# A hybrid decoder trunk on one core: five convolution chunks on TensorE, a layer norm regrouped, gate sums widened, norm factors read from PSUM

### Which function is being tuned?

```python
def rmsnorm(x, g):
    return x * rsqrt(mean(x * x) + EPS) * g

def layernorm(x, g, b):
    xc = x - mean(x)
    return xc * rsqrt(mean(xc * xc) + EPS) * g + b

# layer 0: gates of the delta rule and log-forget sums of the forgetting attention
gc = cumsum(g)            # inside chunks
c  = cumsum(logf)         # over the whole prompt
o, s = gated_delta_rule(q, k, v, g, beta, s0)     # per chunk a triangular inverse, then a scan

# layer 1: Conformer module
u   = h @ w_pw1 + b_pw1
glu = u[..., :1024] * sigmoid(u[..., 1024:])
y   = causal_depthwise_conv(glu, w_dw)            # width 31, per channel
y   = silu(layernorm(y + b_dw, ln_g, ln_b))
out = y @ w_pw2

# every layer: cross-attention into 256 memory tokens, squared-ReLU MLP; at the end a last rmsnorm
```

### What does the change do?

The convolution of chunk 3 moves from VectorE to TensorE (ten halves, the last two into banks 0 and 1 again; GpSimd builds the fifth set of diagonals). VectorE convolves chunks 0 and 1 as before and then chunk 2 alone in two halves of 512. VectorE adds all chunks into one sum, and the mean takes three matmuls on it. The squares are summed over channels chunk by chunk on TensorE into one accumulation: chunks 0 to 4 singly, the last three after two VectorE additions. Norms 4, 5 and 9 read the spread factor in PSUM (banks 3 to 5) instead of a copy. The gate sums are four matmuls of 32 to 64 columns; the sums over earlier tiles are first made on VectorE. One filler matmul is added in steps 3 to 6 of the delta rule's last round.

```diff
...
+        FROM_PSUM = (4, 5, 9)
...
         def pe_norm(pe, n, width):
             if n == 5:
-                for c in range(1, KC):
-                    pe.wait_ge(nm_add, 8 * n + c)
-                    keep_busy(pe, 2)
+                pe_chunk_sums(pe)
             else:
                 keep_busy(pe, 6)
-            pe_sums(pe, n, width)
-            pe_spread(pe, n, width)
+                pe_sums(pe, n, width)
+            pe_spread_thirds(pe, n)
             if n != 9:
                 keep_busy(pe, 7)
...
+        def pe_chunk_sums(pe):
+
+            pe.wait_ge(nm_cp, 5)
+            for c in range(6):
+                if c < 5:
+                    pe.wait_ge(nm_sq, 40 + c + 1)
+                else:
+                    pe.wait_ge(nm_add, 48)
+                for j, (at_, cnt, skip, _) in enumerate(tiles_of(T)):
+                    ins = nc.tensor.matmul(ps[:, 6, j:j + 1], d_sq[:, c % 5, at_:at_ + P], ones[:, 0:1],
+                                           start=(c == 0 and j == 0), stop=(c == 5 and j == QT))
+                ins.then_inc(cm["summed"], 1) if c < 5 else ins.then_inc(nm_sum, 1)
+
+        def pe_spread_thirds(pe, n):
+
+            pe.wait_ge(nm_rc, n + 1)
+            for j, (_, cnt, skip, _) in enumerate(tiles_of(T)):
+                at_ = j * P
+                while cnt:
+                    t, off = at_ // N3, at_ % N3
+                    m = min(cnt, N3 - off)
+                    ins = nc.tensor.matmul(ps[:, 3 + t, off:off + m], sm[:, 16 + j:17 + j].to_broadcast([P, P]),
+                                           ident[:, skip:skip + m], start=True, stop=True)
+                    at_, cnt, skip = at_ + m, cnt - m, skip + m
+            ins.then_inc(nm_bc, 1)
...
-            act_spread(act, n, width)
+
+        def act_layer_norm(act):
+
+            for c in range(KC):
+                act.wait_ge(cm["xc"], c + 1)
+                if c >= 5:
+                    act.wait_ge(cm["summed"], c - 4)
+                nc.scalar.activation(d_sq[:, c % 5], glu_y[:, c, :], ACT.Square).then_inc(nm_sq, 1)
+            act_root(act, 5, T)
...
-            dve.wait_ge(nm_cp, n + 1)
+            dve.wait_ge(nm_bc if n in FROM_PSUM else nm_cp, n + 1)
+            if n == 9:
+                for c in range(KC):
+                    nc.vector.scalar_tensor_tensor(out=thirds(dst[:, c, :]), in0=thirds(src[:, c, :]), scalar=v(gain, c),
+                                                   in1=psum_set(1), op0=ALU.mult, op1=ALU.mult).then_inc(nm_out, 1)
+                return
...
-                nc.vector.scalar_tensor_tensor(out=tt[:, c % 2], in0=src[:, c, :], scalar=v(gain, c), in1=rbc[:, 0:width],
-                                               op0=ALU.mult, op1=ALU.mult).then_inc(nm_t, 1)
+                nc.vector.scalar_tensor_tensor(out=thirds(tt[:, c % 2]), in0=thirds(src[:, c, :]), scalar=v(gain, c),
+                                               in1=psum_set(1) if n in FROM_PSUM else thirds(rbc), op0=ALU.mult, op1=ALU.mult)\
+                    .then_inc(nm_t, 1)
                 if c:
                     rest(c - 1)
             rest(KC - 1)
+            if n in FROM_PSUM:
+                dve.sem_inc(nm_cp, 1)
...
+        lf_before = part(wk, 4200 + 144 * 7, QT, 8)
...
-            for t in range(QT):
-                nc.tensor.matmul(ps[:, 7, 256 + 4 * t:260 + 4 * t], upper[:], gt[:, t, G_G, :], start=True, stop=True)
-            for t in range(QT):
-                nc.tensor.matmul(ps[:, 7, 288 + 4 * t:292 + 4 * t], ones[:], gt[:, t, G_G, :], start=True, stop=True)
-            for t in range(QT):
-                for u in range(t + 1):
-                    ins = nc.tensor.matmul(ps[:, 7, 320 + 8 * t:328 + 8 * t], upper[:] if u == t else ones[:],
-                                           lf[:, u, :], start=(u == 0), stop=(u == t))
-            ins.then_inc(gates_ready, 1)
+            nc.tensor.matmul(ps[:, 7, 256:288], upper[:], gt[:, 0:QT, G_G, :], start=True, stop=True)
+            nc.tensor.matmul(ps[:, 7, 288:320], ones[:], gt[:, 0:QT, G_G, :], start=True, stop=True)
+            nc.tensor.matmul(ps[:, 7, 320:384], upper[:], lf[:, 0:QT, :], start=True, stop=False)
+            nc.tensor.matmul(ps[:, 7, 320:384], ones[:], lf_before, start=False, stop=True).then_inc(gates_ready, 1)
...
+            link(vv.memset(lf_before[:, 0, :], 0.0))
+            for t in range(1, QT):
+                link(vv.tensor_tensor(lf_before[:, t, :], lf_before[:, t - 1, :], lf[:, t - 1, :], ALU.add))
...
                     spread(behind_x(r)[s - 1])
+                    if r == ROUNDS - 1 and s >= 3:
+                        keep_busy(pe, 1)
                     pe.wait_ge(gd["xc"], 6 * r + s)
...
+        d_sum = d_sg[:, 0, :]
+        d_sq = part(la, 10560, 5, T)
...
+        def diagonals(eng_ns, n):
+            w4 = d_w4[:, n].rearrange("p g b -> p (g b)").rearrange("p (x n) -> p x n", n=1).to_broadcast([P, 32, 32])
+            fold = d_fold.rearrange("p (x n) -> p x n", x=1).to_broadcast([P, 32, 32])
+            return eng_ns.tensor_tensor(d_w[n % 4], w4, fold, ALU.mult)
+
+        def pool_fifth(pool):
+            pool.wait_ge(cm["diag"], 4)
+            pool.wait_ge(cm["used"], 2)
+            diagonals(nc.gpsimd, 4).then_inc(cm["diag"], 1)
...
-            for n in range(8):
+            for n in range(10):
                 pe.wait_ge(x4_loaded[n], 80 if n < 4 else 64)
+                if n >= 8:
+                    pe.wait_ge(cm["diag"], 5)
+                    pe.wait_ge(cm["pv"], n - 7)
                 for b in range(8):
                     for g in range(4):
-                        ins = nc.tensor.matmul(ps[32 * g:32 * g + 32, n, :], d_w[n // 2][:, 8 * g + b, :],
+                        ins = nc.tensor.matmul(ps[32 * g:32 * g + 32, n % 8, :], d_w[n // 2 % 4][:, 8 * g + b, :],
                                                x4[:, n % 7, g, 4 * b:4 * b + 512], start=(b == 0), stop=(b == 7))
                 ins.then_inc(cm["used"], 1)
 
         def act_conv_out(act):
-            for n in range(8):
-                c, half = 4 + n // 2, n % 2
+            for n in range(10):
+                c, half = 3 + n // 2, n % 2
                 act.wait_ge(cm["used"], n + 1)
-                nc.scalar.activation(glu[:, c, half * 512:half * 512 + 512], ps[:, n, :], ACT.Identity,
+                nc.scalar.activation(glu[:, c, half * 512:half * 512 + 512], ps[:, n % 8, :], ACT.Identity,
                                      bias=v("b_dw", c)).then_inc(cm["pv"], 1)
...
-            with S["dve"].loop(2, 2 * 36) as i:
-                lag = S["dve"].lag
-                dve.wait_ge(cm["glu"], i * 2 + 4)
-                for step in range(4):
-                    for h in range(2):
-                        lag(rows(i * 2 + h, h, step))
-                for t in range(CC):
-                    for h in range(2):
-                        c = i * 2 + h
-                        x = glu[:, ds(c, 1), :].rearrange("p a n -> p (a n)")
-                        if t == 0:
-                            lag(vv.tensor_scalar(d_y[:, h], x[:, 0:SEQ], w_tap(c, 0), vec[:, ds(c + bd, 1)], ALU.mult, ALU.add))
-                        else:
-                            ins = vv.scalar_tensor_tensor(out=d_y[:, h] if t < CC - 1 else x[:, 0:SEQ], in0=x[:, t:t + SEQ],
-                                                          scalar=w_tap(c, t), in1=d_y[:, h], op0=ALU.mult, op1=ALU.add)
-                            lag(ins) if (t, h) != (CC - 1, 1) else S["dve"].link(ins)
-                lag(put_rows(i * 2, 0))
-                S["dve"].link(put_rows(i * 2 + 1, 1))
-                dve.sem_inc(cm["out"], 2)
-
-            lag = S["dve"].lag
-            dve.wait_ge(cm["glu"], 10)
-            for c in (4, 6):
+            def prepare_rows(c):
                 for step in range(4):
                     for h in range(2):
                         lag(rows(c + h, h, step))
+
+            def tap(t, c, h, x, y):
+                if t == 0:
+                    return vv.tensor_scalar(y, x, w_tap(c, 0), vec[:, ds(c + bd, 1)], ALU.mult, ALU.add)
+                if t < CC - 1:
+                    return vv.scalar_tensor_tensor(out=y, in0=x, scalar=w_tap(c, t), in1=y, op0=ALU.mult, op1=ALU.add)
+                return vv.scalar_tensor_tensor(out=glu[:, c, h:h + x.shape[-1]], in0=x, scalar=w_tap(c, t), in1=y,
+                                               op0=ALU.mult, op1=ALU.add)
+
+            lag = S["dve"].lag
+            dve.wait_ge(cm["glu"], 4)
+            prepare_rows(0)
+            for t in range(CC):
+                for c in range(2):
+                    lag(tap(t, c, 0, glu[:, c, t:t + SEQ], d_y[:, c]))
+            lag(put_rows(0, 0))
+            link(put_rows(1, 1))
+
+            dve.wait_ge(cm["glu"], 6)
+            prepare_rows(2)
+            for t in range(CC):
                 for h in range(2):
-                    dve.wait_ge(cm["pv"], 2 * (c + h - 4) + 2)
```

(113 more changed lines are left out.)

### Where does the old version spend its time?

The page is one execution under the profiler, slowest core; times in us unless marked ns, Lnnn a source line. Parts: engine busy times, 40 slices in busy tenths (PEclk is TensorE's granted clock), DMA queues, the critical chain, the costliest instruction groups (busy, mean ns, idle before and its releaser), DMA issues.

```text
span 3845.5 us, 55378 instructions
## 1 busy us (share of the span) xinstructions
PE 3665.2 (95%) x22657; PEld 3350.4 (87%) x22657; DVE 1507.0 (39%) x1547; ACT 706.4 (18%) x1030; POOL 1198.6 (31%) x654
## 2 busy tenths in 40 slices
PE   9988899899999989999999999989998999999997
PEld 7766667688898978999999999938997999999997
DVE  3046398634153063312121336995206431213132
ACT  3034322222211131201010111113113120101010
POOL 2010111223231403443444446603140444434442
PEclk9999999999699999999999999999999999999998
DMA  2000155643423342111111111231333211111111
GB/s 91 33 12 0 64 184 165 132 124 113 140 66 120 131 156 77 45 44 49 44 50 44 50 39 56 84 77 39 112 133 145 77 45 49 44 49 44 49 44 61
DMA packets 87243, 296.27 MB, mean 77 GB/s; under 512 B 10937, under 2 KB 12106, under 8 KB 80434
## 3 DMA queue, kind: packets, MB, share of 16 engines
q1 hardware_dynamic: 69906, 198.02, 16.8%
q0 software_dynamic: 17184, 95.99, 7.1%
HBM read 268.08 MB, written 26.94 MB: 77 GB/s over the span
## 4 chain that ended last, share of the span: by engine, by line
PE 80%; issue 8%; DVE 7%; ACT 3%; DMA 1%; POOL 1%; DVEq 0%; POOLq 0%; SPq 0%; ACTq 0%
PE ps L619 52%; PE ps L589 6%; PE ps L604 2%; PE ps L690 2%; PE ps L1491 1%; PE ps L1871 1%; PE ps L1866 1%; PE ps L850 1%; PE ps L1484 1%; PE ps L1493 1%; PE ps L869 1%; PE ps L1449 1%; DVE la L2361 1%; PE ps L860 1%; DVE xT L2093 1%
## 5 line engine op out<-in xcount | busy, mean ns | idle before, releaser
L304 POOL TENSOR_TENSOR w_hi<-w_raw,ones 128x1024 fp32r<-128x1024 f32 x192 | 466.1, 2428 | 1269.6 <-PE ps L619 1157.7
L619 PE MATMUL ps<-h_hi,w_hi 128*128 128x344 f32 x3072 | 656.3, 322 | 16.2 <-DVE h_lo L562 11.1
L619 PE MATMUL ps<-h_lo,w_hi 128*128 128x344 f32 x3072 | 654.0, 321 | 0.0
L619 PE MATMUL ps<-h_hi,w_lo 128*128 128x344 f32 x3072 | 651.3, 320 | 0.0
L619 PEld LDWEIGHTS ps<-h_hi,w_hi 128*128 128x128 f32 x3072 | 518.3, 189 | 21.6 <-DVE h_lo L562 11.1
L619 PEld LDWEIGHTS ps<-h_lo,w_hi 128*128 128x128 f32 x3072 | 521.8, 190 | 0.0
L619 PEld LDWEIGHTS ps<-h_hi,w_lo 128*128 128x128 f32 x3072 | 514.2, 189 | 0.0
L305 POOL TENSOR_TENSOR w_lo<-w_raw,w_hi 128x1024 fp32r<-128x1024 f32 x192 | 500.1, 2605 | 15.1
L619 PE MATMUL ps<-a_hi,w_hi 128*128 128x344 f32 x1536 | 326.2, 321 | 0.0
L619 PE MATMUL ps<-a_lo,w_hi 128*128 128x344 f32 x1536 | 325.9, 320 | 0.0
L619 PE MATMUL ps<-a_hi,w_lo 128*128 128x344 f32 x1536 | 324.3, 319 | 0.0
(11 more groups left out here) (444 smaller groups left out, 4251.7 us busy)
## 6 DMA issues: line engine op xcount, KB each, us to landing
w_raw<-wallb SPq DMA_DIRECT2D x224, 512.0 KB, 3.4
xT<-vpool SPq DMA_DIRECT2D x128, 256.0 KB, 2.9
xT<-kpool SPq DMA_DIRECT2D x64, 256.0 KB, 2.9
xT<-kpool POOLq DMA_DIRECT2D x64, 256.0 KB, 3.7
xT<-cmk POOLq DMA_DIRECT2D x16, 1024.0 KB, 5.1
la<-cmv POOLq DMA_DIRECT2D x14, 1024.0 KB, 7.3
w<-wall SPq DMA_DIRECT2D x13, 1024.0 KB, 5.0
x<-x_spill SPq DMA_DIRECT2D x32, 270.0 KB, 11.0
```

Of the source, the lines that this page charges most:

```text
L304: S["pool"].link(nc.gpsimd.tensor_tensor(w_hi[:, s], w_raw[:, s], one, ALU.mult))
L619: ins = nc.tensor.matmul(ps[:, 3 * (j % 2) + n, 0:N3], wt[:, j % 2, k, :], src[:, k, n * N3:(n + 1) * N3], start=(k == chunks[0] and n_pas ...
```

### How fast was the old version?

| | |
|---|---|
| median of 3 runs | 3846.01 us (3839.89 to 3849.09) |
| the profiled execution's own time | 3847.32 us |
| its span in the profile | 3845.5 us |
| busy share of the span: TensorE, VectorE, ScalarE, GpSimd | 95%, 39%, 18%, 31% |
| share of the chain of waits: TensorE, VectorE, ScalarE | 80%, 7%, 3% |
| k projection (192 matmuls) from 79.96 us; q projection (192) from 152.70 us | 55.52 us; 58.15 us |
| granted clock, 135 to 140, 140 to 145, 145 to 150 us | 1.00, 0.56, 0.50 |
| granted clock, 960 to 970, 970 to 980, 980 to 1010 us | 1.00, 0.67, 0.50 |
| a doubling step of the last round, from 962.08 us and from 979.85 us | 7.4 us; 13.24 us |
| convolution matmuls on TensorE, busy in all (384 and 128 instructions) | 41.4 + 13.9 us |
| DMA share and rate, 2491 to 2540 us | 0.89, 192 GB/s |
| granted clock, 2540 to 2592 and 2592 to 2627 us | 0.90, 0.86 |

### Faster or slower?

New time over old: 0.9871, so faster.

The changed kernel took 3796.51 us (median of 4 runs, 3793.02 to 3799.59) against 3847.33 us (4 runs, 3839.89 to 3849.09): a ratio of 0.9871, 95% interval 0.9854 to 0.9888, so 50.8 us less by the medians. The forecast was 3792 us, range 3776 to 3816, with 54 us to gain. The profiled span fell from 3845.5 to 3793.0 us, 52.5 us.

What follows compares the result with a forecast made beforehand. TensorE, busy for 95% of the span and 80% of the chain of waits, was taken as the bound. Gains of 18 + 16 + 14 + 4 + 2 = 54 us gave 3792 us, range 3776 to 3816.

Steps and rivals of the forecast that it cites:

- Gate sums, 18 us forecast: Gate sums: four wide matmuls take about 1.5 us instead of 17.2, and the projection behind saves 2.6 us; gain 18 us.
- Filler, 16 us: Delta rule's last round: a filler in the 0.6 us eviction wait holds the clock; 19 us at stake, 16 us counted.
- Fifth chunk on TensorE and VectorE's one sum for the mean, 14 us: Convolution: TensorE becomes the bound, ten halves about 69 us; mean ready at about 2565 instead of 2579.12, gain 14 us.
- Layer norm, 4 us and 1 us for the missing copy: Layer norm: summing squares (8.84 us) goes mostly behind the subtraction, clock likely lost, net 4 us; no factor copy, 1 us.
- Norms 4 and 9, 1 us in all for the missing copy: The other two norms: leaving out the copy of the factor gains 1 us in the two together.
- The strongest way to a slower kernel: Shifted copies delay the mean 11 us, halved clock through norm and first pw2 tile 15 us, fillers useless: about 3855 us; slower 0.02.

### Why was the prediction right, and which term was wrong?

The changed kernel took 3796.5 us against 3847.3, 50.8 us less; 54 were forecast, the sum of the terms below. The main cause is TensorE on the longest chain in layer 0: 104 narrow records of gate sums gone, and one filler a step that keeps the clock at its high level in the delta rule's last round. These two places, changed alone, took the kernel to 0.9942 and 0.9957 of its time, about 22 and 16.5 us; all the rest of the change alone to 0.9975, about 10 us. That the total came so near is in part luck: in the two profiles the layer norm is 7.5 us worse than forecast, and the filler's 19.5 us, 3.5 more than forecast, belong to that pair of executions.

- *Gate sums, 18 us forecast: right.* The narrow matmuls took 17.2 us and now take 0.84; the projection behind them, which had started at the low clock, takes 55.59 us instead of 58.15. That is 19 us. About 6 us of it were the clock under the narrow matmuls, an estimate from their pace at either level (0.105 and 0.19 us each), and 2.6 us the clock behind them. The prefix sums that VectorE got are hidden, as the forecast said.
- *Filler, 16 us: right, by its cause too.* The forecast was that one filler in each wait for ScalarE's eviction would keep the clock up. With the filler alone the granted clock stayed at 1.00 from 970 to 980 us, where it had been 0.67. With fillers in the last two steps only, the clock fell in step 3 (0.85 from 950 to 960 us) and was 0.50 from 960 to 1000 us, and the kernel lost about 15 us of the gain. What I did not see: without the filler the loss changes from one execution to the next. The delta rule took 303.1, 303.2, 295.1 and 291.2 us in four traces without it and 282.9 to 283.6 us in nine with it, so the pair of profiles shows 19.5 us, the timed runs with the filler alone 16.5.
- *Fifth chunk on TensorE and VectorE's one sum for the mean, 14 us: right.* From the end of the product ahead of the convolution (pw1) to the mean subtraction 94.3 us became 81.3. TensorE became the bound, as forecast: the ten halves run for 68.87 us without a gap (69 were forecast). Neither half of this step works alone: with the mean summed by 24 matmuls behind the five chunks 12 of the 13 us were gone, and with the one sum but four chunks the kernel was 0.2% slower than before, because the additions (8.8 us) stood on VectorE, which was then the bound.
- *Layer norm, 4 us and 1 us for the missing copy: wrong, in its sign.* The step that failed is the price of the clock: the forecast saw that six rounds of one-column matmuls, which sum the squares over channels, would lose it, and still counted a net gain. First subtraction to first scaling rose from 26.4 to 29.0 us, 2.5 us lost, and to between 28.6 and 31.1 in all six traces of this code. The rounds run for 21.18 us; the clock fell to 0.50 under them and the spread of the factor behind them took 4.67 us instead of 2.19. The forecast also left out that fourteen fillers went with the old additions: under them the granted clock of the kernel before rose from 0.52 to 1.00 ahead of its sums. With the squares summed the old way, fillers included, the stretch took 25.4 us. With wide matmuls adding the squares in PSUM the clock stayed at 1.00 through the rounds and the stretch took 22.0 us, an added copy and nine sums included. So it is not the rounds' dependence on ScalarE and VectorE. It is the narrow matmuls at the low clock: at 2.18 us a round, as at the high clock, six would take 13 us, an estimate. Of the wide form and the clock, no run changes one alone; and in a second trace of the wide sums the clock dipped to 0.58 for 3 us and came back.
- *Norms 4 and 9, 1 us in all for the missing copy: it depends on the clock.* The spread into three banks takes eleven matmuls instead of nine. With the granted clock at 1.00 in the spread, sums to scaling takes 5.44 us without the copy and 6.12 with it, 0.7 us gained in each norm; at the low clock 7.68 and 7.55 to 7.63, nothing gained. The level changes from one execution to the next. In the two profiles norm 4 went from 7.62 to 7.68 us and norm 9 from 7.57 to 6.01.
- *The strongest way to a slower kernel (copies 11 us late, 15 us of halved clock, fillers without effect) came true only in a small part.* The shifted copies hold the convolution's start back by 8.8 us after the pw1 product, 7.4 before (and 7.4 in one other trace of the changed convolution), and nothing afterwards. The fillers held the clock. The halved clock in the layer norm did come, at some 7 us against the wide matmuls, not 15.

Besides these, the two profiles differ by stages that the change does not touch: the stretch behind the q projection, through the forgetting attention, took between 258.7 and 266.4 us over the fourteen traces, with no order by kernel, the stretch from the output product to the first cross-attention product 170.6 to 174.9 us. They net to a few us here, and they can hide gains under 10 us in the times of single runs. What sets them is open.

The Trainium skill, "TensorE: Matmul & The Clock Gate", in "What's actually happening", says that "the default state is throttled, and activity releases the throttle". The trace agrees on the two levels and on the rise (0.52 to 1.00 under the fourteen fillers). The Trainium skill's table in that section connects the low level with idling; there the trace differs: the clock fell under the narrow matmuls while TensorE was shown busy for 5.00 of 5.00 us, and the measurement decides. Why these trains lose it is open.

### What carries over to other kernels?

Look for stretches in which TensorE is busy and the granted clock is 0.50: there the length is not the work alone, and merging narrow matmuls into wide ones can pay twice, in the stage (16.4 us here) and in the one behind it (2.6 us). A filler is worth trying where the chain waits for another engine anyway. One filler a step kept a high clock in the delta rule; single fillers after the fall brought nothing back there, while a train of fourteen in the kernel before did bring it back. Ahead of each round of one-column matmuls a filler only made the train longer (35.5 us instead of 29.0). When work moves off a bound, ask in the same step what becomes the bound, and move its extra work away too: the fifth chunk and the one sum were worth 13 us together, and singly 1.0 us and a loss.

### What did the runs show of the hardware?

- A round of nine one-column matmuls (18 records) took 1.92 to 2.18 us at the high clock and 3.63 us at the low one. The eleven matmuls that spread a norm's factor took 2.63 us at the high clock and 4.87 us at the low one.
- One filler of 320 columns took 0.65 us on the chain where the clock was up and 1.17 to 1.27 us where it was down.
- The scaling took 1.29 us a chunk with its factor in PSUM and 1.29 us with the copy in SBUF. The Trainium skill, "VectorE: DVE Perf Modes", "Why PSUM operands drop a tier", says that any PSUM operand caps fp32 at the single rate; the trace agrees in so far as PSUM costs this fp32 instruction nothing, as the two equal times show.
- On VectorE a tap of 512 columns took 0.67 us (eleven in 7.37), a tap of 1,024 in the kernel before 1.20 us (60 in 71.84): two halves cost 0.14 us more than one whole. GpSimd was shown in one long product beside the first and nearly idle beside the second.
